# Final norm of a decoder step: two of three inverse roots and a third of the scaled outputs moved into the last down products

## The chip, the cores and the metric

The kernel runs on one core of a Trainium2 chip. The metric is the device time of one execution in microseconds (us), as a median over runs. The engines are TensorE (PE, with PEld its weight loads), VectorE (DVE), ScalarE (ACT), GpSimd (POOL) and SyncE (SP), which run their own instruction streams and meet at semaphores. Transfers (DMA) are issued from SP's or ScalarE's stream and carried out by 16 DMA engines. On-chip memory is SBUF (128 partitions) and, for matmul results, PSUM (8 banks of 2 KB a partition).

## The reference

One inference step of a two-layer decoder trunk with model width 1024: 1024 prompt tokens and 8 sequences of 4 new tokens, together T = 1056 token columns. Layer 0 is a Conformer convolution module, layer 1 stick-breaking attention over a shared K/V; each is followed by a SwiGLU feed-forward block, and at the end stands one RMSNorm. What matters for the change is the end of the last block and the norm:

```python
def rms_norm(x, g):
    xf = x.astype(jnp.float32)
    y = xf * lax.rsqrt(jnp.mean(xf * xf, axis=-1, keepdims=True) + RMS_EPS)
    return (y * g.astype(jnp.float32)).astype(x.dtype)

def swiglu(h, w_gate, w_up, w_down):
    return (jax.nn.silu(h @ w_gate) * (h @ w_up)) @ w_down
...
        xp = xp + swiglu(rms_norm(xp, norm_ffn[l]), ffn_w_gate[l], ffn_w_up[l], ffn_w_down[l])
        xs = xs + swiglu(rms_norm(xs, norm_ffn[l]), ffn_w_gate[l], ffn_w_up[l], ffn_w_down[l])

    y_prompt = rms_norm(xp, final_norm)
    y_sample = rms_norm(xs, final_norm)
```

## The kernel before

The residual stream stays in SBUF as `x`, 128 partitions x 8 channel chunks (`c`, KC = 8) x 1056 tokens in three token groups (`tg`, NTG = 3) of 352 columns (TG). A "tile" below is one chunk of one group, 128 x 352 fp32 numbers. Every fp32 product is made as three products of rounded halves (`wh`/`wl`, `xh`/`xl`, `hh`/`hl`), so a down tile is six matmuls of 352 columns.

The order of work is written out by hand, one stream for each engine, and semaphores say what waits for what. Feed-forward block `f0` belongs to layer 0, `f1` to layer 1. Both are the same code. They run in 11 groups (NG) of 256 hidden channels. For each group TensorE makes gate and up products (L1343), VectorE scales them by the inverse root of the norm (L978), ScalarE and VectorE make the hidden tile, and then TensorE makes 24 down tiles (`down_tile`, L1483) into two PSUM banks in turn, which VectorE adds to `x` (L1145). A down tile waits until the tile two before it has been added (`f.add`).

The down tiles of the last group go group by group (all chunks of token group 0, then 1, then 2) and carry the next norm's statistics with them, tile by tile:
- VectorE adds the tile to `x` (L1159). In `f0` it also makes low halves of earlier tiles (`split_lo`, L972).
- ScalarE squares the new tile of `x` into one of two buffers `sq` (`square`, L699; in `f0` it also makes the high half, L710). Square j waits until addition j-2 has read the buffer.
- GpSimd adds the square to the sum `ssq` of its token group (`sum_squares`, L619). Additions are numbered 0 to 23 below, as tiles and squares are.
- TensorE, when it has made all eight tiles of group 1 or 2, makes the mean over the channels for the group before it (`mean_square`, L1355, a matmul of `ssq` with a constant matrix), "mean 0" and "mean 1". Mean 2 is made behind everything, when GpSimd has made addition 23.

After the last tile of `f1` ScalarE loads the function table for logarithm and exponential (L688) and makes three inverse roots (`inv_rms`, L705 and L707), one for each token group, as exp(-0.5 ln(mean + eps)). VectorE then scales the 24 tiles of `x` in place by the final norm's weights and the root (L1318, a scalar_tensor_tensor with `x` and `rstd`, both in SBUF, as operands). ScalarE issues 24 transfers to the output `y_t`, one for each scaled tile (L948), behind its three roots, and waits for them. SP issues the weight transfers, the last of them (L445) some 85 us before the end, and nothing after them. GpSimd splits the weights into halves (L607, L609) until it begins the sums.

After `f0` the K projection follows at once on TensorE, with mean 2 of that norm behind its second tile.

Of the kernel before, what the change touches and what calls it, by code (L numbers as in the profile page):

```python
# [159 lines left out]
def build(nc, x_t, params, wstream, w_bands, conv_state, cache_kt, cache_v, page_table, bias_row, bias_dec,  # L160
# [274 lines left out]
    def _(sp):  # L435
# [126 lines left out]
        while unit < U_FFN1 + 2:  # L562
            load_unit(unit)
            unit += 1
        load_units(U_FFN1 + 2, UNITS)


    @block.gpsimd
# [117 lines left out]
    def _(act):  # L686
# [97 lines left out]
        def ffn(f, n_next, g_next):  # L784
            def tile(it, jj, cc, parity, tg):

                j = it * 6 + (f.hidden + jj)
                act.wait_ge(f.scaled, it * 12 + (2 * (f.hidden + jj) + 1))
                act.wait_ge(f.mul, j + 2)
                act.activation(sg[:, jj % 2], A[jj % 3][:, 0:TG], ACT.Silu).then_inc(f.silu, 1)  # L790
                act.wait_ge(f.mul, j + 4)
                act.activation(hh[:, 2 * parity + cc, tgs(tg)], B[jj % 3][:, 0:TG], ACT.Copy).then_inc(f.hi, 1)  # L792

            def group(it, parity, jobs=GROUP_JOBS):
                for jj, (cc, tg) in enumerate(jobs):
                    tile(it, jj, cc, parity, tg)

            group(0, 0, FIRST_GROUP_JOBS)
            with act.Fori(0, NG // 2) as it:
                act.wait_ge(f.down, it * 48 + (f.outs + 1))  # L800
                group(it * 2 + 1, 1)
                act.wait_ge(f.down, it * 48 + (f.outs + 25))
                group(it * 2 + 2, 0)
            for tg in range(NTG):
                for c in range(KC):
                    j = tg * KC + c
                    act.wait_ge(f.add, f.outs + 2 + 24 * (NG - 1) + j + 1)
                    if g_next is not None:
                        split_hi(n_next, g_next, c, tg)
                    square(n_next, j, x[:, c, tgs(tg)])  # L810

        act.wait_ge(Glu.dec_saved, 16)
        for n in range(2):
# [125 lines left out]
        ffn(f1, n_fin, None)  # L939


        table(LN_EXP_SET)
        for tg in range(NTG):
            inv_rms(n_fin, tg, B[tg])
        for tg in range(NTG):
            for c in range(KC):
                act.wait_ge(y_ready, tg * KC + c + 1)
                act.dma_start(y_t[c * P:(c + 1) * P, tgs(tg)], x[:, c, tgs(tg)]).then_inc(y_out, 16)  # L948
        act.wait_ge(y_out, 16 * NTG * KC)


    @block.vector
    def _(v):
# [165 lines left out]
                    split_lo(n_ffn0, "g_ffn0", c, tg)  # L1119


        def ffn(f, n, n_next, g_next):
            def group(it, parity, jobs=GROUP_JOBS):
                for jj, (cc, tg) in enumerate(jobs):
# [30 lines left out]
            for tg in range(NTG):  # L1155
                for c in range(KC):
                    j = tg * KC + c
                    v.wait_ge(f.down, f.outs + (NG - 1) * 24 + j + 2)
                    v.tensor_tensor(x[:, c, tgs(tg)], DN[j % 2][:, 0:TG], x[:, c, tgs(tg)], ALU.add)\  # L1159
                     .then_inc(f.add, 1)  # L1160
                    if g_next is not None and 3 * low < 2 * j:
                        split_lo(n_next, g_next, low % KC, low // KC)
                        low += 1
# [148 lines left out]
        for c in range(KC):  # L1312
            split_lo(n_ffn1, "g_ffn1", c, 2)
        ffn(f1, n_ffn1, n_fin, None)
        for tg in range(NTG):
            v.wait_ge(n_fin.rstd, tg + 1)
            for c in range(KC):
                v.scalar_tensor_tensor(out=x[:, c, tgs(tg)], in0=x[:, c, tgs(tg)], scalar=pcol("g_final", c),  # L1318
                                       in1=rstd[:, tgs(tg)], op0=ALU.mult, op1=ALU.mult).then_inc(y_ready, 1)


    @block.tensor
    def _(pe):
# [136 lines left out]
        def ffn(f, first_unit, n_in, n_next, late_norm):  # L1460
# [53 lines left out]
            for tg in range(NTG):  # L1514
                for c in range(KC):
                    release = (tg == 0 and c == 0) or (tg == NTG - 1 and c == KC // 2)
                    down_tile(s0, 0, c, tg, tg * KC + c, NG - 1, release)
                if tg:
                    mean_square(n_next, tg - 1, B[tg - 1], tg * KC)

        ffn(f0, U_FFN0, n_ffn0, n_kv, late_ffn0)

# [261 lines left out]
```

## Time and profile before

| | us |
|---|---|
| median of 3 runs | 2825.0 (2823.93 to 2825.05) |
| profiled execution, its own time | 2822.14 |
| its span, first to last instruction | 2820.4 |
| TensorE busy | 2692.4 (95% of the span) |
| GpSimd busy | 945.0 (34%) |
| VectorE busy | 1242.4 (44%) |
| ScalarE busy | 588.6 (21%) |
| mean granted TensorE clock | 0.971 of full speed |

The span begins with the first instruction and ends with the last. A line of a timeline has the start and the length in us, the engine, the line of the kernel, the operation and its operands, and a count where several are merged; a merged line runs from the first start to the last end. The chain of waits is followed back from the last instruction: at each step to what released it. Start times of both feed-forward blocks are given from the span's start; the last down tiles of `f0` lie at 1194 to 1222 us, those of `f1` at 2777 to 2800 us.

### The profile page before, as it was taken

The page shows a single profiled execution, that of the slowest core. Times are in us where ns is not written, and L with a number is a line of the kernel's source. Part 1 is how long each engine was busy: PE and PEld are TensorE (multiplying, and loading weights), DVE is VectorE, ACT ScalarE, POOL GpSimd, SP SyncE. Part 2 cuts the span into 40 slices and gives each one's busy share as a digit, 9 for nine tenths or more (in the row PEclk, how much of TensorE's full clock was granted, in tenths as well). Part 3 has the DMA queues.
Part 4 walks back from the last instruction along what each step waited for, and adds up shares of the span by engine and source line. Part 5 has one row for each costly group of instructions (what it writes and reads, how often), then busy time and mean ns, then how long its engine had stood idle before and what let it go on. Part 6 is the DMA issues. An engine that isn't in the chain of part 4 may idle for free.

```text
span 2820.4 us, 42901 instructions
## 1 busy us (share of the span) xinstructions
PE 2692.4 (95%) x17140; PEld 2638.9 (94%) x17140; DVE 1242.4 (44%) x2019; ACT 588.6 (21%) x1067; POOL 945.0 (34%) x687
## 2 busy tenths in 40 slices
PE   6999799999999999998998999999999999999997
PEld 6999599999999999998998999999899999999996
DVE  7566554333333333362243888611523333333335
ACT  4000543000000000041023888500210000000002
POOL 3222033222222222362232666504432222222224
PEclk9999899999999999999999999977899999999998
DMA  4334311111111111126236444333211111111111
GB/s 160 96 103 119 107 46 38 45 45 46 45 46 45 45 46 46 46 86 188 81 84 174 111 110 108 102 112 127 68 45 46 45 45 46 45 46 45 46 45 62
DMA packets 119247, 210.77 MB, mean 75 GB/s; under 512 B 33923, under 2 KB 77315, under 8 KB 118820
## 3 DMA queue, kind: packets, MB, share of 16 engines
q1 hardware_dynamic: 88644, 171.64, 20.1%
q10 hardware_dynamic: 30432, 36.62, 4.5%
q8 instruction: 135, 2.21, 0.3%
q14 instruction: 36, 0.29, 0.0%
HBM read 168.84 MB, written 39.39 MB: 74 GB/s over the span
## 4 chain that ended last, share of the span: by engine, by line
PE 83%; DVE 7%; ACT 3%; DMA 3%; ACTq 2%; issue 1%; POOL 1%; DVEq 0%; POOLq 0%; SPq 0%
PE bank L1343 51%; PE bank L1483 16%; PE bank L1589 5%; PE bank L1399 2%; PE bank L1573 2%; DVE xl L972 2%; PE bank L1560 1%; PE bank L1657 1%; DMA k_split<-stage_l 1%; PE bank L1561 1%; ACTq L831 1%; PE bank L1619 1%; DMA q_split<-stage_l 1%; DVE stage L1174 1%; POOL ssq L619 1%
## 5 line engine op out<-in xcount | busy, mean ns | idle before, releaser
L1343 PE MATMUL bank<-xh,wh 128*128 128x352 f32 x3456 | 1139.0, 330 | 45.3 <-DVE xl L972 17.4
L1343 PE MATMUL bank<-xl,wh 128*128 128x352 f32 x3456 | 1123.4, 325 | 0.0
L1343 PE MATMUL bank<-xh,wl 128*128 128x352 f32 x3456 | 1123.3, 325 | 0.0
L1343 PEld LDWEIGHTS bank<-xh,wh 128*128 128x128 f32 x3456 | 661.8, 191 | 57.2 <-issue 35.2
L607 POOL CAST wh<-w_raw 128x1024 fp32r<-128x1024 f32 x180 | 189.9, 1055 | 1551.0 <-PE bank L1343 1348.6
L1343 PEld LDWEIGHTS bank<-xl,wh 128*128 128x128 f32 x3456 | 662.9, 192 | 1.1 <-issue 0.2
L1343 PEld LDWEIGHTS bank<-xh,wl 128*128 128x128 f32 x3456 | 661.3, 191 | 0.0
L978 DVE TENSOR_TENSOR bank<-bank,rstd 128x352 f32<-128x352 f32 x312 | 150.3, 527 | 713.5 <-PE bank L1343 713.5
L609 POOL TENSOR_TENSOR wl<-w_raw,wh 128x1024 fp32r<-128x1024 f32 x180 | 448.3, 2490 | 14.4
L1483 PE MATMUL bank<-hh,wh 128*128 128x352 f32 x1056 | 344.4, 326 | 29.1 <-DVE x L1145 26.6
L1483 PE MATMUL bank<-hl,wh 128*128 128x352 f32 x1056 | 339.5, 321 | 0.0
L1483 PE MATMUL bank<-hh,wl 128*128 128x352 f32 x1056 | 339.0, 321 | 0.0
L1145 DVE TENSOR_TENSOR x<-bank,x 128x352 f32<-128x352 f32 x480 | 249.8, 524 | 198.8 <-PE bank L1483 198.8
L790 ACT ACTIVATE sg<-bank 128x352 f32<-128x352 f32 x132 | 61.5, 466 | 1208.1 <-DVE bank L978 1208.1
L1483 PEld LDWEIGHTS bank<-hh,wh 128*128 128x128 f32 x1056 | 198.2, 188 | 38.1 <-DVE x L1145 32.5
L1483 PEld LDWEIGHTS bank<-hl,wh 128*128 128x128 f32 x1056 | 198.4, 188 | 0.2
L1483 PEld LDWEIGHTS bank<-hh,wl 128*128 128x128 f32 x1056 | 198.1, 188 | 0.0
L1589 PE MATMUL bank<-at_sb,v_sb 128*128 128x128 f32 x1152 | 157.1, 279 | 0.4 <-DVE at_sb L1257 0.4
L1589 PEld LDWEIGHTS bank<-at_sb,v_sb 128*128 128x128 f32 x1152 | 142.6, 192 | 5.5 <-DVE at_sb L1257 0.6
L1174 DVE SCALAR_TENSOR_TENSOR stage<-bank,rstd 128x352 f32<-128x352 f32 x72 | 37.3, 520 | 153.8 <-PE bank L1343 63.5
L699 ACT ACTIVATE sq<-x 128x352 f32<-128x352 f32 x96 | 47.7, 498 | 252.9 <-DVE x L1303 163.3
L1137 DVE TENSOR_TENSOR hl<-bank,hh 128x352 fp32r<-128x352 f32 x132 | 69.3, 525 | 70.3 <-ACT hh L792 70.3
(160 smaller groups left out, 2413.1 us busy)
## 6 DMA issues: line engine op xcount, KB each, us to landing
w_raw<-wstream SPq DMA_DIRECT2D x196, 512.0 KB, 3.5
k_sb<-k_split SPq DMA_DIRECT2D x16, 512.0 KB, 3.6
kp<-cache_kt SPq DMA_DIRECT2D x16, 512.0 KB, 3.4
vp<-cache_v SPq DMA_DIRECT2D x16, 512.0 KB, 3.9
cv<-x_t ACTq DMA_DIRECT2D x3, 1408.0 KB, 13.7
x<-x_t SPq DMA_DIRECT2D x3, 1408.0 KB, 10.7
k_t<-stage ACTq DMA_DIRECT2D x8, 528.0 KB, 3.0
y_t<-x ACTq DMA_DIRECT2D x24, 176.0 KB, 2.0
```

Of the source, the lines that this page charges most:

```text
L607: pool.tensor_copy(wh[:, slot], w_raw[:, r]).then_inc(w_hi, 1)
L609: pool.tensor_tensor(wl[:, slot], w_raw[:, r], wh[:, slot].bitcast(F32), ALU.subtract)\
L790: act.activation(sg[:, jj % 2], A[jj % 3][:, 0:TG], ACT.Silu).then_inc(f.silu, 1)
L972: v.scalar_tensor_tensor(out=xl[:, c, tgs(tg)], in0=x[:, c, tgs(tg)], scalar=pcol(g_name, c), in1=xh[:, c, tgs(tg)].bitcast(F32), op0=ALU. ...
L978: return v.tensor_tensor(bank[:, 0:TG], bank[:, 0:TG], rstd[:, tgs(tg)], ALU.mult)
L1137: v.tensor_tensor(hl[:, slot, tgs(tg)], hidden, hh[:, slot, tgs(tg)].bitcast(F32), ALU.subtract).then_inc(f.lo, 1)
L1145: v.tensor_tensor(x[:, c, tgs(tg)], DN[n % 2][:, 0:TG], x[:, c, tgs(tg)], ALU.add)\
L1174: v.scalar_tensor_tensor(out=stage[:, c % 2, tgs(tg)], in0=banks[j % 6][:, 0:TG], scalar=scale, in1=rstd[:, tgs(tg)], op0=ALU.mult, op1=AL ...
L1343: mm = pe.matmul(out, a[:, slot, w], b[:, k, tgs(tg)], start=(k == 0 and i == 0), stop=(k == KC - 1 and i == 2))
L1399: mm = pe.matmul(DN[half][:, g * MP:(g + 1) * MP], bands[:, half, g * SHIFTS + n].rearrange("p q j -> p (q j)"), u_ph[:, c % 2, half * HAL ...
L1483: mm = pe.matmul(DN[n % 2][:, 0:TG], a[:, s + c // 4, w], b[:, 2 * parity + kk, tgs(tg)], start=first, stop=(kk == 1 and i == 2))
L1589: mm = pe.matmul(out, v_sb[:, seg.low + b, DH * e:DH * e + P], at_sb[:, g % AT_TILES, seg.off + b * P:seg.off + (b + 1) * P], start=(g % P ...
```

## The change

Four things, all at the end of a feed-forward block:
- TensorE: mean 0 and mean 1 stand four tiles earlier, between chunks 3 and 4 of the next token group. This is in both blocks.
- ScalarE, `f1` only: the table load stands ahead of the squares, and roots 0 and 1 stand behind squares 12 and 20. Root 2 stays behind all squares.
- VectorE, `f1` only: the eight scalings of token group 0 stand behind the sums of tiles 16 to 23, one behind each. The other 16 stay behind all sums.
- The 24 output transfers and the wait for them stand on SP instead of ScalarE.

```diff
--- before.py
+++ after.py
@@ -563,6 +563,11 @@
             load_unit(unit)
             unit += 1
         load_units(U_FFN1 + 2, UNITS)
+        for tg in range(NTG):
+            for c in range(KC):
+                sp.wait_ge(y_ready, tg * KC + c + 1)
+                sp.dma_start(y_t[c * P:(c + 1) * P, tgs(tg)], x[:, c, tgs(tg)]).then_inc(y_out, 16)
+        sp.wait_ge(y_out, 16 * NTG * KC)
 
 
     @block.gpsimd
@@ -801,6 +806,8 @@
                 group(it * 2 + 1, 1)
                 act.wait_ge(f.down, it * 48 + (f.outs + 25))
                 group(it * 2 + 2, 0)
+            if g_next is None:
+                table(LN_EXP_SET)
             for tg in range(NTG):
                 for c in range(KC):
                     j = tg * KC + c
@@ -808,6 +815,8 @@
                     if g_next is not None:
                         split_hi(n_next, g_next, c, tg)
                     square(n_next, j, x[:, c, tgs(tg)])
+                    if g_next is None and tg and c == KC // 2:
+                        inv_rms(n_next, tg - 1, B[tg - 1])
 
         act.wait_ge(Glu.dec_saved, 16)
         for n in range(2):
@@ -939,14 +948,7 @@
         ffn(f1, n_fin, None)
 
 
-        table(LN_EXP_SET)
-        for tg in range(NTG):
-            inv_rms(n_fin, tg, B[tg])
-        for tg in range(NTG):
-            for c in range(KC):
-                act.wait_ge(y_ready, tg * KC + c + 1)
-                act.dma_start(y_t[c * P:(c + 1) * P, tgs(tg)], x[:, c, tgs(tg)]).then_inc(y_out, 16)
-        act.wait_ge(y_out, 16 * NTG * KC)
+        inv_rms(n_fin, NTG - 1, B[NTG - 1])
 
 
     @block.vector
@@ -1119,6 +1121,12 @@
                     split_lo(n_ffn0, "g_ffn0", c, tg)
 
 
+        def final_scale(tg, c):
+            if c == 0:
+                v.wait_ge(n_fin.rstd, tg + 1)
+            v.scalar_tensor_tensor(out=x[:, c, tgs(tg)], in0=x[:, c, tgs(tg)], scalar=pcol("g_final", c),
+                                   in1=rstd[:, tgs(tg)], op0=ALU.mult, op1=ALU.mult).then_inc(y_ready, 1)
+
         def ffn(f, n, n_next, g_next):
             def group(it, parity, jobs=GROUP_JOBS):
                 for jj, (cc, tg) in enumerate(jobs):
@@ -1158,6 +1166,8 @@
                     v.wait_ge(f.down, f.outs + (NG - 1) * 24 + j + 2)
                     v.tensor_tensor(x[:, c, tgs(tg)], DN[j % 2][:, 0:TG], x[:, c, tgs(tg)], ALU.add)\
                      .then_inc(f.add, 1)
+                    if g_next is None and tg == NTG - 1:
+                        final_scale(0, c)
                     if g_next is not None and 3 * low < 2 * j:
                         split_lo(n_next, g_next, low % KC, low // KC)
                         low += 1
@@ -1312,11 +1322,9 @@
         for c in range(KC):
             split_lo(n_ffn1, "g_ffn1", c, 2)
         ffn(f1, n_ffn1, n_fin, None)
-        for tg in range(NTG):
-            v.wait_ge(n_fin.rstd, tg + 1)
+        for tg in range(1, NTG):
             for c in range(KC):
-                v.scalar_tensor_tensor(out=x[:, c, tgs(tg)], in0=x[:, c, tgs(tg)], scalar=pcol("g_final", c),
-                                       in1=rstd[:, tgs(tg)], op0=ALU.mult, op1=ALU.mult).then_inc(y_ready, 1)
+                final_scale(tg, c)
 
 
     @block.tensor
@@ -1515,8 +1523,8 @@
                 for c in range(KC):
                     release = (tg == 0 and c == 0) or (tg == NTG - 1 and c == KC // 2)
                     down_tile(s0, 0, c, tg, tg * KC + c, NG - 1, release)
-                if tg:
-                    mean_square(n_next, tg - 1, B[tg - 1], tg * KC)
+                    if tg and c == KC // 2 - 1:
+                        mean_square(n_next, tg - 1, B[tg - 1], tg * KC)
 
         ffn(f0, U_FFN0, n_ffn0, n_kv, late_ffn0)
```

ScalarE from the loop's end in `f1` to the program's end, before. `sq<-x` are the squares, `lnv` and `rstd` the two halves of a root, bank3 to bank5 the means of the three token groups.

```order
L699 ACTIVATE sq<-x 128x352 [waits fin_ssq,ffn_add] x24
L688 ACT_TABLE_LOAD
L705 ACTIVATE lnv<-bank3,eps 128x352 [waits fin_ms]
L707 ACTIVATE rstd<-lnv 128x352 [waits fin_ln]
L705 ACTIVATE lnv<-bank4,eps 128x352 [waits fin_ms,fin_rstd]
L707 ACTIVATE rstd<-lnv 128x352 [waits fin_ln]
L705 ACTIVATE lnv<-bank5,eps 128x352 [waits fin_ms,fin_rstd]
L707 ACTIVATE rstd<-lnv 128x352 [waits fin_ln]
L948 DMA y_t<-x 128x352 [waits y_ready] x24
L1697 UNCONDITIONAL_BRANCH [waits y_out]
```

The same stretch after the change (line numbers are those of the changed kernel):

```order
L693 ACT_TABLE_LOAD
L704 ACTIVATE sq<-x 128x352 [waits fin_ssq,ffn_add] x13
L710 ACTIVATE lnv<-bank3,eps 128x352 [waits fin_ms]
L712 ACTIVATE rstd<-lnv 128x352 [waits fin_ln]
L704 ACTIVATE sq<-x 128x352 [waits fin_ssq,ffn_add] x8
L710 ACTIVATE lnv<-bank4,eps 128x352 [waits fin_ms,fin_rstd]
L712 ACTIVATE rstd<-lnv 128x352 [waits fin_ln]
L704 ACTIVATE sq<-x 128x352 [waits fin_ssq,ffn_add] x3
L710 ACTIVATE lnv<-bank5,eps 128x352 [waits fin_ms,fin_rstd]
L712 ACTIVATE rstd<-lnv 128x352 [waits fin_ln]
L1705 UNCONDITIONAL_BRANCH
```

The table load and two roots have moved ahead of squares 0, 13 and 21, and no transfer is left on this engine.

VectorE's last instructions in `f1`, before. `x<-bank,x` are the sums, `x<-x,par,rstd` the scalings.

```order
L1159 TENSOR_TENSOR x<-bank,x 128x352 [waits ffn_down] x24
L1318 SCALAR_TENSOR_TENSOR x<-x,par,rstd 128x352 [waits fin_rstd]
L1318 SCALAR_TENSOR_TENSOR x<-x,par,rstd 128x352 x7
L1318 SCALAR_TENSOR_TENSOR x<-x,par,rstd 128x352 [waits fin_rstd]
L1318 SCALAR_TENSOR_TENSOR x<-x,par,rstd 128x352 x7
L1318 SCALAR_TENSOR_TENSOR x<-x,par,rstd 128x352 [waits fin_rstd]
L1318 SCALAR_TENSOR_TENSOR x<-x,par,rstd 128x352 x7
```

The same after the change, from the sums of groups 0 and 1; between the fourth row and the sixth the pair of sum and scaling repeats:

```order
L1167 TENSOR_TENSOR x<-bank,x 128x352 [waits ffn_down] x17
L1127 SCALAR_TENSOR_TENSOR x<-x,par,rstd 128x352 [waits fin_rstd]
L1167 TENSOR_TENSOR x<-bank,x 128x352 [waits ffn_down]
L1127 SCALAR_TENSOR_TENSOR x<-x,par,rstd 128x352
...
L1127 SCALAR_TENSOR_TENSOR x<-x,par,rstd 128x352 [waits fin_rstd]
L1127 SCALAR_TENSOR_TENSOR x<-x,par,rstd 128x352 x7
L1127 SCALAR_TENSOR_TENSOR x<-x,par,rstd 128x352 [waits fin_rstd]
L1127 SCALAR_TENSOR_TENSOR x<-x,par,rstd 128x352 x7
```

Eight scalings have moved in between the last eight sums, and the first of them brings the wait for root 0 in front of the sum of tile 17.

## Rows read from the trace of the kernel before

**Rows 1.** the chain of waits, last 45 us: start, length, what

```profile
2778.00 0.96 POOL ssq L619
...
2801.86 0.50 ACT sq L699
2802.37 1.28 ACT L688
...
2804.78 6.54 DVE x L1318 x13
```

**Rows 2.** GpSimd's timeline, last feed-forward: start, length, line, out<-in, count

```profile
2778.00 25.91 POOL L619 TENSOR_TENSOR ssq<-ssq,sq 128x352 f32<-128x352 f32 x24 [21.96 <-ACT sq L699]
...
2793.24 0.94 POOL L619 TENSOR_TENSOR ssq<-ssq,sq 128x352 f32<-128x352 f32 x1
...
2802.98 0.93 POOL L619 TENSOR_TENSOR ssq<-ssq,sq 128x352 f32<-128x352 f32 x1
```

**Rows 3.** VectorE's timeline, last feed-forward; in brackets idle time and releaser

```profile
2792.73 0.53 DVE L1159 TENSOR_TENSOR x<-bank,x 128x352 f32<-128x352 f32 x1 [1.04 <-PE bank L1483]
...
2799.49 0.53 DVE L1159 TENSOR_TENSOR x<-bank,x 128x352 f32<-128x352 f32 x1 [0.44 <-PE bank L1483]
2804.78 11.99 DVE L1318 SCALAR_TENSOR_TENSOR x<-x,par,rstd 128x352 f32<-128x352 f32 x24 [4.76 <-ACT rstd L707]
...
2816.20 0.58 DVE L1318 SCALAR_TENSOR_TENSOR x<-x,par,rstd 128x352 f32<-128x352 f32 x1
```

**Rows 4.** the last output transfer's issue, and landing times of all 24

```profile
2817.99 0.47 ACTq L948 DMA_DIRECT2D y_t<-x  x1
...
DMA to landing us min/median/max: 1.9/2.0/2.0
```

**Rows 5.** ScalarE's timeline, last feed-forward

```profile
2789.93 0.50 ACT L699 ACTIVATE sq<-x 128x352 f32<-128x352 f32 x1 [0.59 <-POOL ssq L619]
2791.02 0.50 ACT L699 ACTIVATE sq<-x 128x352 f32<-128x352 f32 x1 [0.59 <-POOL ssq L619]
...
2805.90 0.56 ACT L705 ACTIVATE lnv<-bank,eps 128x352 f32<-128x352 f32 x1
2806.49 0.50 ACT L707 ACTIVATE rstd<-lnv 128x352 f32<-128x352 f32 x1
```

**Rows 6.** TensorE's timeline, mean 2 of the last norm (two passes)

```profile
2803.96 1.54 PE L1355 MATMUL bank<-ssq,mean_w 128*128 128x352 f32 x2 [3.91 <-POOL ssq L619]
```

**Rows 7.** windows: stretch, length, busy and count by engine, granted clock, DMA

```profile
2803.00:2806.00 3.00, 1.54 (x2) 0.50 (x2) 1.22 (x3) 2.86 (x6) 0.91 (x1) 0.50 0.00 0
1218.00:1222.00 4.00, 3.90 (x24) 3.26 (x22) 3.86 (x6) 3.37 (x8) 3.53 (x4) 1.00 0.00 0
```

**Rows 8.** VectorE's timeline, tail of the first feed-forward

```profile
1210.71 1.25 DVE L972 SCALAR_TENSOR_TENSOR xl<-x,par,xh 128x352 fp32r<-128x352 f32 x1
1211.89 0.51 DVE L1159 TENSOR_TENSOR x<-bank,x 128x352 f32<-128x352 f32 x1
1212.32 0.83 DVE L972 SCALAR_TENSOR_TENSOR xl<-x,par,xh 128x352 fp32r<-128x352 f32 x1
```

**Rows 9.** GpSimd's timeline, tail of the first feed-forward

```profile
1209.44 1.04 POOL L619 TENSOR_TENSOR ssq<-ssq,sq 128x352 f32<-128x352 f32 x1
...
1210.63 0.95 POOL L619 TENSOR_TENSOR ssq<-ssq,sq 128x352 f32<-128x352 f32 x1
...
1216.37 1.05 POOL L619 TENSOR_TENSOR ssq<-ssq,sq 128x352 f32<-128x352 f32 x1
```

**Rows 10.** all additions of squares: durations ns min/median/max, first and last start

```profile
L619 POOL TENSOR_TENSOR ssq<-ssq,sq x48: 922/948/1268, 1198.7 to 2803.0; 128x352 f32<-128x352 f32 x48
```

**Rows 11.** TensorE's timeline, tail of the first feed-forward

```profile
1217.10 0.43 PE L1483 MATMUL bank<-hh,wh 128*128 128x352 f32 x1
...
1221.64 0.75 PE L1355 MATMUL bank<-ssq,mean_w 128*128 128x352 f32 x2
```

**Rows 12.** a transfer issued on SP: durations ns min/median/max

```profile
L452 SPq DMA_DIRECT2D w_band<-w_bands x8: 425/599/602, 1.8 to 251.9; - x8
```

## The prediction, made before the changed kernel ran

> **What bounds the kernel now.** I read the granted clock first (0.971 over the run, so the time is not a clock story), then the chain of waits from its end, then the timelines of each engine over the last 45 us, and last the same stretch of the first feed-forward block, where the operations that the change puts side by side already stand side by side.
>
> TensorE is busy 95% of the span, so over most of the program only TensorE's work counts. The last 43 us are different. The chain [rows 1] leaves TensorE at 2778.0 and follows GpSimd's additions of squares to 2801.9, then the last square on ScalarE, a table load of 1.28, a logarithm and an exponential, and 24 scalings on VectorE. The reader is to see three serial pieces there:
> - GpSimd adds 24 squares in 25.91 us, one every 1.09 [rows 2]; the last starts at 2802.98 and ends at 2803.91. TensorE's 24 down tiles come every 0.96 and their last sum is made at 2799.49 [rows 3]. So GpSimd, not TensorE, is last in the down stage.
> - The 24 scalings stand back to back, 11.99 us, one every 0.495; the last ends at 2816.20 + 0.58 = 2816.78 [rows 3].
> - ScalarE issues the 24 output transfers only after all its roots are done (from 2806.49, beside the last exponential [rows 5]), while the first scaled tile is there at 2804.78 + 0.58 = 2805.4. It stays behind by as much: its last issue starts at 2817.99, 1.2 after the last tile, and the span ends 2.43 later, at 2820.4; landing takes 2.0 of it [rows 4].
>
> The profiled execution took 2822.14 us with a span of 2820.4, so 1.7 us lie around it; it is 2.9 us under the median of 2825.0. I work out a gain on the profiled execution and take it off the median. A measurement of this kernel can tell about 0.2%, 5.65 us, from no change.
>
> **What goes, and at what price.** (1) The table load moves ahead of the squares, where ScalarE has been idle for over 20 us: free, and 1.28 us leave the path between the last square and the first root. That alone is no gain any longer, since the first group's root will be made much earlier. (2) Roots 0 and 1 now stand between squares. A root is 0.56 + 0.50 us plus two gaps of 0.03 [rows 5]. Square 12 ends at 2790.43; the root would end at 2791.54; square 13 then runs to 2792.06 instead of 2791.52, and addition 13 is due at 2778.00 + 13 x 1.09 = 2792.17. It just fits, with 0.0 to 0.1 of stall each time. What hides it is the second squares buffer; without it the price would be 0.5 per root. (3) TensorE's two means move four tiles up. Mean 0 needs addition 7, done at 2778.00 + 7 x 1.09 + 0.94 = 2786.6; tile 12's sum is at 2788.3 (2792.73 less four tiles of 0.95 and the 0.6 of the mean [rows 3]), so TensorE arrives at 2787.3: no wait. Mean 1 needs addition 15, done at 2795.3 to 2795.6, and TensorE arrives at about 2796.0. No wait. The 0.6 of mean 0 falls on tiles 12 to 15, behind which GpSimd is late anyway.
>
> **The scalings of group 0** are the step that costs. Eight of them move out of the last 12 us: 8 x 0.495 = 3.96 saved there if they were free. They now stand beside GpSimd's additions. Both read two operands from SBUF. The first block's tail shows what that does: a scalar_tensor_tensor there, which is 0.58 alone, takes 1.25 and 0.83 [rows 8]; the first of them ends at 1211.96, 0.38 after the GpSimd addition of 1210.63 ends [rows 9], while the sums from PSUM keep their 0.51; and the additions come every 1.19 instead of 1.09 (1209.44 to 1210.63) and last 1.04 instead of 0.94 [rows 9, 2]. So one scaling fits in between two additions, VectorE runs at GpSimd's pace, and each costs GpSimd 0.10.
>
> The Trainium skill, page "SBUF — State Buffer", section "Who interferes with whom", says that a VectorE instruction with two SBUF inputs contends with a GpSimd instruction that reads SBUF, and that the later one blocks fully until the first is done. The trace agrees that VectorE is blocked, but not that the two spans add up: that would be a pitch of 0.94 + 0.58 = 1.52, and the rows show 1.19.
>
> Step by step, with VectorE and GpSimd in that lock from tile 16 (sum at 2792.73, scaling issued at 2793.2, addition 14 at 2793.24):
> - Additions 14 to 23: nine pitches of 1.185 and a last one of 1.04 from 2793.24: end at 2804.9 to 2805.2 (before: 2803.91), so 1.0 to 1.3 lost.
> - VectorE's cycle of sum and scaling is 1.0, under 1.185. Sum 17 at 2794.5, then one per pitch, sum 23 at 2801.6; square 23 is released by addition 21 at 2802.5, so the sums don't delay GpSimd.
> - One scaling per addition: ten are through (all of group 0, two of group 1) 0.38 after the last addition, at 2805.3. Fourteen remain, alone on the port: 14 x 0.495 = 6.93, end at 2812.2.
> - Root 2: mean at 2804.95, 1.54 us [rows 6] (TensorE has been idle for 4 us and the granted clock is 0.50, [rows 7]), 0.1, logarithm and exponential 1.1: 2807.7, or 2808.0 with the later end. The sixteenth scaling is through at 2808.2. So this root is just in time; if late by x, the end is late by x.
>
> **The output transfers.** On SP nothing is queued ahead: the weight transfers are long issued. Group 0 leaves during the down tiles, at one per 1.19. The last fourteen tiles come at 0.495 and the 24 issues in a row on ScalarE stand 0.50 apart, (2817.99 - 2806.49)/23 [rows 4, 5]. So under 0.1 of lag at the end, plus 0.1 for the semaphore, plus the same 2.43 to the end. 2812.2 + 0.2 + 2.43 = 2814.8; 2820.4 - 2814.8 = 5.6. With the other order at tile 16 (the scaling ahead of addition 14, one more scaling through by the end) VectorE ends at 2812.1 and the gain is 5.7. I take 5.6. No trace row has an output tile on SP; the nearest row on SP is a transfer of 164 KB of 1312-byte rows with 0.60 an issue [rows 12], the nearest in form is ScalarE's 0.47 [rows 4], and I take the latter.
>
> **The first block** gets the moved means too. There VectorE sets the pace of the tiles. Mean 1 stands ahead of tile 20 instead of behind tile 23 (1221.64, after which the K projection begins at 1222.2, [rows 11]). It waits for addition 15, 1216.37 + 1.05 = 1217.42 [rows 9], where TensorE had been idle anyway until 1217.10 for VectorE. Tile 20 then starts at 1218.06 instead of 1217.10; four tiles of 0.96 bring the K projection to 1221.9 instead of 1222.2. Mean 0 may lose 0.1 to 0.2 the same way. Bounds: 0.6 gained, if all of it goes into idle time, and 0.5 lost, if neither does. I take 0.2 gained.
>
> Sum: 5.6 + 0.2 = 5.8 us, so 2816.3 for a profiled execution and 2825.0 - 5.8 = 2819.2 for the median. Its own range is 2818.4 to 2820.3.
>
> **Rivals.**
> - Free scalings: GpSimd keeps 1.09. Then the end is set by root 2: 2803.96 + 1.54 + 0.1 + 1.1 = 2806.7, eight scalings (4.05) to 2810.8, + 2.6 = 2813.4; gain 7.0 + 0.2, 2817.8. For it: the scalings alone are 0.58, and output and input lie in other tiles than GpSimd's. Against it: rows 8 and 9.
> - A dearer lock: each scaling comes first and costs the addition a whole one. The longest addition is 1.268 [rows 10], a pitch of 1.41: last end 2793.24 + 9 x 1.41 + 1.27 = 2807.2, + 0.38 or less + 6.93 + 2.6 = 2817.0, gain 3.5, 2821.5. For it: this order is seen where VectorE starts just ahead of GpSimd. Against: with 1.0 of work in a cycle VectorE always finds the addition running. By the rule of the Trainium skill cited above (page "SBUF — State Buffer", section "Who interferes with whom") the pitch would be 1.52 and the gain an estimated 2.4.
> - Slow issue on SP: 0.60 + 0.04 an issue instead of 0.50. The last fourteen fall behind by 14 x (0.64 - 0.495) = 2.0; gain 3.9, 2821.1. For it: rows 12. Against: it was a load behind another transfer, and ScalarE's rows carry nearly the same rows of 1408 bytes.
> - Slower than before: TensorE, stopped at the moved means, has its clock lowered to 1.2 GHz in the first block's tail, where the K projection follows. At 0.50 a tile of 0.96 takes 1.92 [rows 7]. It decides from six tiles' worth (5.8 us) of work at half clock; over 0.2% slower needs twelve, 2831. For it: after 4 us of idle the level is 0.50. Against: in the first block's tail TensorE waits at several tiles now and the row has 1.00 [rows 7].
>
> **Chances.** Forecast 0.62, free scalings 0.10, dearer lock 0.08, slow SP 0.14, slower 0.04, the rest near no change. The forecast lies on the bound of 5.65 itself and is split 0.36 over it to 0.26 under. Faster by over 0.2%: 0.36 + 0.10 + 0.01 = 0.47; slower by over 0.2%: 0.04; within: 0.49. Range 2816.9 to 2822.8: from beyond the free scalings to past the dearer lock.
>
> **What would show it.** In the profile after: scalings of group 0 with a mean of 1.0 to 1.2 us, later ones 0.58; GpSimd's additions with a pitch of 1.09 up to the thirteenth or fourteenth and about 1.18 from there; its last end at 2804.9 to 2805.2 counted on the old times; sum 23 two us later than now; the wait of the third root's scaling under 0.3 us; from the last scaling to the span's end 2.7. Wrong would be: group 0's scalings at 0.58 (then 7 us), additions of 1.2 and more (3.5), SP's issues over 0.5 and a growing lag, a clock under 1.00 at the K projection, or a third root that VectorE waits for by more than 0.5 us.

## The result, and the profile after the change

Timed over 20 runs each on the same chips, the changed kernel took 2816.4 us in the median (2810.8 to 2820.9) and the kernel before 2822.8 (2816.6 to 2828.6). The ratio is 0.9979, with a 95% interval of 0.9971 to 0.9987: 5.9 us faster, between 3.7 and 8.2 (the two medians differ by 6.4). The forecast of a gain of 5.8 us stands on that; the forecast time of 2819.2 and its lower end of 2816.9 do not. The median measured lies 0.5 us under the range.

The profiled execution took 2812.77 us with a span of 2811.0, 9.4 less than the one before. Two numbers split each span: the *body*, from the start to the first sum of the last down products (2776.86 before, 2773.43 after), and the *tail*, from there to the end (43.54 and 37.57). Of the 9.4 us, 3.4 lie in the body and 6.0 in the tail. Offsets "into the tail" below are counted from that first sum.

VectorE in the tail of the changed kernel (start, length, line, operation, count; in brackets the idle time and who ended it):

```profile
2773.43 0.52 DVE L1167 TENSOR_TENSOR x<-bank,x 128x352 f32<-128x352 f32 x1 [0.43 <-PE bank L1491]
...
2789.73 0.58 DVE L1127 SCALAR_TENSOR_TENSOR x<-x,par,rstd 128x352 f32<-128x352 f32 x1
2790.24 0.53 DVE L1167 TENSOR_TENSOR x<-bank,x 128x352 f32<-128x352 f32 x1
2790.68 0.82 DVE L1127 SCALAR_TENSOR_TENSOR x<-x,par,rstd 128x352 f32<-128x352 f32 x1
2791.42 0.51 DVE L1167 TENSOR_TENSOR x<-bank,x 128x352 f32<-128x352 f32 x1
2791.86 0.83 DVE L1127 SCALAR_TENSOR_TENSOR x<-x,par,rstd 128x352 f32<-128x352 f32 x1
...
2794.22 0.52 DVE L1167 TENSOR_TENSOR x<-bank,x 128x352 f32<-128x352 f32 x1 [0.35 <-PE bank L1491]
2794.66 0.57 DVE L1127 SCALAR_TENSOR_TENSOR x<-x,par,rstd 128x352 f32<-128x352 f32 x1
...
2797.98 10.76 DVE L1127 SCALAR_TENSOR_TENSOR x<-x,par,rstd 128x352 f32<-128x352 f32 x17
```

The reader is to see the scalings of group 0 between the sums, and their lengths: 0.82 and 0.83 where GpSimd is in the way, 0.58 and 0.57 at the two places where VectorE came first. The merged last line runs without a gap to 2808.74, so VectorE never waits for root 2. GpSimd beside it:

```profile
2774.57 27.34 POOL L624 TENSOR_TENSOR ssq<-ssq,sq 128x352 f32<-128x352 f32 x24 [21.94 <-ACT sq L704]
...
2789.83 1.29 POOL L624 TENSOR_TENSOR ssq<-ssq,sq 128x352 f32<-128x352 f32 x1
...
2791.26 1.05 POOL L624 TENSOR_TENSOR ssq<-ssq,sq 128x352 f32<-128x352 f32 x1
...
2792.45 1.04 POOL L624 TENSOR_TENSOR ssq<-ssq,sq 128x352 f32<-128x352 f32 x1
...
2794.82 1.22 POOL L624 TENSOR_TENSOR ssq<-ssq,sq 128x352 f32<-128x352 f32 x1
```

24 additions take 27.34 us where they took 25.91 [rows 2]. Beside the scalings they stand 1.19 apart (2791.26 to 2792.45), and 1.43 where a scaling went first (2789.83 to 2791.26, with an addition of 1.29).

ScalarE (a root between two squares, and the last root), then SP's last issue:

```profile
2786.50 0.50 ACT L704 ACTIVATE sq<-x 128x352 f32<-128x352 f32 x1 [0.60 <-POOL ssq L624]
2786.91 0.53 ACT L710 ACTIVATE lnv<-bank,eps 128x352 f32<-128x352 f32 x1
2787.47 0.50 ACT L712 ACTIVATE rstd<-lnv 128x352 f32<-128x352 f32 x1
2787.88 0.48 ACT L704 ACTIVATE sq<-x 128x352 f32<-128x352 f32 x1
...
2803.57 0.55 ACT L710 ACTIVATE lnv<-bank,eps 128x352 f32<-128x352 f32 x1 [3.40 <-PE bank L1363]
...
2808.76 0.37 SPq L569 DMA_DIRECT2D y_t<-x  x1
```

The root fits between the squares, as rows 5 said it would. SP's last issue starts 0.02 after the last scaling and the span ends 2.24 later; before, it started 1.2 after and the span ended 2.41 later (2820.4 - 2817.99 [rows 4]; the prediction has 2.43).

### The profile page after: what moved, and what is told of

Its sections match the earlier page's. It is cut to its first block, busy times and chain, and to the rows that moved or that the text cites. A ratio compares the mean times of both kernels' runs of the same rounds, so it can differ in the third digit from the quotient of the medians.

```text
span 2811.0 us, 42901 instructions
## 1 busy us (share of the span) xinstructions
PE 2691.1 (96%) x17140; PEld 2638.0 (94%) x17140; DVE 1244.4 (44%) x2019; ACT 587.6 (21%) x1067; POOL 946.9 (34%) x687
## 4 chain that ended last, share of the span: by engine, by line
PE 83%; DVE 7%; DMA 3%; ACT 3%; ACTq 2%; issue 1%; POOL 1%; DVEq 0%; POOLq 0%; SPq 0%
PE bank L1351 51%; PE bank L1491 15%; PE bank L1597 5%; PE bank L1407 2%; PE bank L1581 2%; DVE xl L974 1%; PE bank L1665 1%; PE bank L1568 1%; PE bank L1569 1%; DMA k_split<-stage_l 1%; ACTq L840 1%; POOL ssq L624 1%; PE bank L1627 1%; DMA q_split<-stage_l 1%; DVE stage L1184 1%
```

## The experiments

All are read by their profile's tail and, where it matters, by the *first block's step*, from its first late sum (the first sum of `f0`'s last down products) to the first K scaling, VectorE's first scaling of a K product (41.12 before, 41.46 after). These two repeat within 0.06 us for most kernels; the whole time scatters by several us from run to run, as the timed runs above show.

### The level: the kernel before and the changed kernel once more

No edit.

> The kernel before, once more. Two measures are read off every profile here: the body, from the span's start to the first sum of the last down products (2776.9 us before, 2773.4 in the changed kernel), and the tail, from there to the span's end (43.5 and 37.6). Theory: the level of a run is set by the body, which differs from execution to execution by several us through waits for transfers in the first 310 us; so the body here lies anywhere from 2770 to 2782 and the tail is 43.5 again within 0.2. Rival: the 3.4 us that the changed kernel's body was shorter belong to the change, and this body is 2776.9 within 1.

Measured: body 2776.88, tail 43.52, first block's step 41.16.

> The changed kernel, once more. Theory (the body varies, the tail does not): tail 37.6 within 0.2, body anywhere from 2768 to 2780. Rival (the shorter body belongs to the change): body 2773.4 within 1. The first block's step, from its first late sum to the first K scaling, was 41.12 before and 41.46 after; if moving the means costs there, it is 41.4 to 41.5 here and 41.1 in the run of the kernel before.

Measured: body 2772.71, tail 37.59, first block's step 41.48. These two bodies lie near the first two, where the rival had them, and could not decide between the theories. The later runs could: the changed kernel, in its third profile (the last but one run below), had a body of 2783.23 and a tail of 37.57. That is 10.5 us more body than in the second profile, with the same program. So the 3.4 us of the first pair are within the scatter, and the tail is not touched by it.

The body scatters mostly in another place than I had expected. Over twelve profiles the first 350 us differ by 4.7 us, and all of the 3.4 us of the first pair lie there. The stages from the first late sum to the output projection differ by 3.8 us (625.8 to 629.6), and what stands behind the output projection by 0.5 (750.2 to 750.7). The largest part, 12.9 us, is in one stage, the output projection with the decode products (from the first sum of L1303 of the kernel before to its last; L1313 in the changed one). One line of each profile's windows follows (stretch, length, busy and count by engine, granted clock, DMA share, GB/s). The kernel before:

```profile
1820.30:2026.20 205.90, 200.49 (x1124) 192.12 (x1125) 58.23 (x71) 26.98 (x54) 68.53 (x65) 0.78 0.36 123
```

The kernel with the means alone moved:

```profile
1819.60:2019.10 199.50, 193.78 (x1122) 186.12 (x1123) 58.19 (x70) 26.99 (x54) 68.07 (x65) 0.81 0.37 127
```

The changed kernel in its third profile:

```profile
1819.90:2032.30 212.40, 206.85 (x1122) 198.89 (x1123) 57.15 (x70) 26.97 (x54) 67.87 (x65) 0.76 0.35 119
```

The same matmuls take 199.5 to 212.4 us, and the granted clock goes with it, 0.81 to 0.76: length times clock is about 161 us in all three. These are means over stretches at the two levels, 2.4 GHz (1.00) and 1.2 GHz (0.50); in the kernel before, 1823.0 to 1829.0 us has 0.50 and 1816.6 to 1822.6 us has 1.00, with TensorE busy without a gap in both. The changed kernel itself had 202.8, 206.0 and 212.4. None of its instructions in this stage differ from those before. Why the clock is granted differently from one execution to the next is not shown.

### The port: the root read from PSUM

```diff
-            act.activation(rstd[:, tgs(tg)], lnv[:], ACT.Exp, scale=-0.5).then_inc(n.rstd, 1)
+            act.activation(bank[:, 0:TG] if n is n_fin else rstd[:, tgs(tg)], lnv[:], ACT.Exp,
+                           scale=-0.5).then_inc(n.rstd, 1)
...
-                                   in1=rstd[:, tgs(tg)], op0=ALU.mult, op1=ALU.mult).then_inc(y_ready, 1)
+                                   in1=B[tg][:, 0:TG], op0=ALU.mult, op1=ALU.mult).then_inc(y_ready, 1)
```

> The changed kernel with one edit: the exponential of the final norm writes the root into its mean's PSUM bank and the scalings read it from there, so a scaling has one SBUF operand in place of two. Theory (shared SBUF port): GpSimd's additions 14 to 23 go back from 1.17 to 1.09 apart and group 0's scalings from 0.83 and 1.25 to under 0.6; the last addition ends 1.3 us earlier (27.1 after the first sum in place of 28.5) and root 2 then sets the end: 27.1 + 2.7 + 8 x 0.5 + 2.7 = 36.5, 1.1 less than 37.6. Rival (the additions are late for another reason: the roots between ScalarE's squares, or the transfers reading SBUF): additions still 1.17 apart and a tail of 37.4 to 37.6.

Measured: tail 36.21. VectorE, then GpSimd, of this kernel:

```profile
2794.98 0.57 DVE L1128 SCALAR_TENSOR_TENSOR x<-x,par,bank 128x352 f32<-128x352 f32 x1
2795.50 0.53 DVE L1168 TENSOR_TENSOR x<-bank,x 128x352 f32<-128x352 f32 x1
2795.94 0.57 DVE L1128 SCALAR_TENSOR_TENSOR x<-x,par,bank 128x352 f32<-128x352 f32 x1
...
2808.57 4.02 DVE L1128 SCALAR_TENSOR_TENSOR x<-x,par,bank 128x352 f32<-128x352 f32 x8 [1.70 <-ACT bank L712]
```

```profile
2779.82 25.96 POOL L624 TENSOR_TENSOR ssq<-ssq,sq 128x352 f32<-128x352 f32 x24 [21.95 <-ACT sq L704]
```

Every scaling is 0.57 and the 24 additions are back to 25.96 us, though the same scalings stand at the same places, with the same roots between the squares and the same transfers on SP. Only the root has moved: the exponential writes it to PSUM, and the scalings have no second SBUF operand. The rival falls: the contention comes with that operand. With it gone the wait for root 2 appears, 1.70 us, as the prediction's rival of free scalings had it. The price of the contention in the changed kernel is 37.57 - 36.21 = 1.4 us, as far as root 2 lets it be seen.

### The place of group 0's scalings

```diff
-                    if g_next is None and tg == NTG - 1:
-                        final_scale(0, c)
...
-        for tg in range(1, NTG):
+        for tg in range(NTG):
             for c in range(KC):
                 final_scale(tg, c)
```

> The changed kernel with the scalings of group 0 back behind all sums; the roots between the squares and the transfers on SP stay. Theory: additions 1.09 apart until the sums are done, last addition's end at 27.1 to 27.4 after the first sum, and the 24 scalings start when the sums are done, at 23.8: two or three of them beside additions at 1.17, 21 at 0.495, so the last ends at 27.4 + 0.4 + 10.4 = 38.2 and the tail is 40.9: group 0's place in the down stage is worth 3.3 of the 6.0. Rival (the roots and transfers gave nearly all): 38.5 or less.

Measured: tail 40.08. VectorE's last two lines:

```profile
2802.91 0.52 DVE L1167 TENSOR_TENSOR x<-bank,x 128x352 f32<-128x352 f32 x1 [0.44 <-PE bank L1489]
2803.36 13.99 DVE L1127 SCALAR_TENSOR_TENSOR x<-x,par,rstd 128x352 f32<-128x352 f32 x24
```

The scalings start 23.7 into the tail and take 13.99 for 24, where 11.99 is their time alone [rows 3]: the first stand beside GpSimd's last additions. They end 37.7 into the tail and the span 2.35 later. I had expected 38.2 and 2.7, so the 0.8 us of error are half one and half the other. Placing the eight scalings is worth 40.08 - 37.57 = 2.5 us, not 3.3. The other 3.5 of the tail's gain come from the roots and the transfers together.

### The queue of the output transfers

```diff
-        for tg in range(NTG):
-            for c in range(KC):
-                sp.wait_ge(y_ready, tg * KC + c + 1)
-                sp.dma_start(y_t[c * P:(c + 1) * P, tgs(tg)], x[:, c, tgs(tg)]).then_inc(y_out, 16)
-        sp.wait_ge(y_out, 16 * NTG * KC)
...
         inv_rms(n_fin, NTG - 1, B[NTG - 1])
+        for tg in range(NTG):
+            for c in range(KC):
+                act.wait_ge(y_ready, tg * KC + c + 1)
+                act.dma_start(y_t[c * P:(c + 1) * P, tgs(tg)], x[:, c, tgs(tg)]).then_inc(y_out, 16)
+        act.wait_ge(y_out, 16 * NTG * KC)
```

> The changed kernel with the 24 output transfers and their wait back on ScalarE, behind root 2. Theory: the first issue starts with the last exponential, 30.7 us after the first sum, when 12 tiles or more are waiting; at 0.50 an issue (what 24 in a row took before) the last starts at 42.2 and the tail is 44.6, longer than before the change (43.5). If an issue on ScalarE needs only the 0.36 of the first one when nothing is in front of it, the transfers themselves (0.48 each) still set the pace and the tail is 44 or more. Rival (the move to SP brings only the 1.2 us by which ScalarE was behind): 38.8.

Measured: tail 44.15. ScalarE's queue, the last root and the transfers:

```profile
2805.40 0.50 ACT L707 ACTIVATE rstd<-lnv 128x352 f32<-128x352 f32 x1
2805.41 11.97 ACTq L950 DMA_DIRECT2D y_t<-x  x24
```

Without the move to SP the rest of the change makes the tail longer than before, 44.15 against 43.54. The scalings are done 35.3 into the tail, but all 24 issues wait behind root 2 and then take 11.97 us, 0.50 each. The transfers themselves are then close to what the DMA engines carry: their busy share in this stretch is 0.96 (the last number but one).

```profile
2806.00:2817.00 11.00, 0.00 (x0) 0.00 (x0) 4.45 (x9) 0.00 (x0) 0.00 (x0) 0.50 0.96 347
```

My forecast of 44.6 was right in this, and the two edits turn out to depend on each other. Moving the transfers is worth 44.15 - 37.57 = 6.6 us once the roots and scalings stand early. Before the change it could have saved only the 1.2 us by which ScalarE was behind; that last figure is argued from rows 4 and was not run.

### The means

First the changed kernel with the first block's means back behind the eighth tile:

```diff
-                    if tg and c == KC // 2 - 1:
+                    if n_next is n_fin and tg and c == KC // 2 - 1:
                         mean_square(n_next, tg - 1, B[tg - 1], tg * KC)
+                if n_next is not n_fin and tg:
+                    mean_square(n_next, tg - 1, B[tg - 1], tg * KC)
```

> The changed kernel, but in the first feed-forward block the two means stand behind the eighth tile again. Theory: TensorE's stall for GpSimd's additions there (0.25 to 0.45 each) is what lengthened the step from the first late sum to the first K scaling from 41.12 to 41.46; here it is 41.1 and the tail stays at 37.6. Rival: the 0.3 is scatter between executions, and it is 41.4 again or anything from 40.9 to 41.7.

Measured: first block's step 41.14, tail 37.59. Then the kernel before with nothing but the means moved, in both blocks:

```diff
-                if tg:
-                    mean_square(n_next, tg - 1, B[tg - 1], tg * KC)
+                    if tg and c == KC // 2 - 1:
+                        mean_square(n_next, tg - 1, B[tg - 1], tg * KC)
```

> The kernel before with nothing changed but the place of the means, in both blocks. Theory: nothing gained in the tail, 43.5 within 0.2, since GpSimd's additions are last and the roots still wait for all squares; the first block's step is 41.4 to 41.5. Rival: the earlier means alone shorten the tail by their 0.6, to 42.9.

Measured: tail 43.56, first block's step 41.47. So the means alone bring nothing in the tail, and the first block's step is 0.33 longer with them. Over the profiles, the step is 41.46 to 41.48 in seven with the moved means, and 41.12 to 41.18 in four of the five without them. The fifth, the second profile of the further version below, has 41.68. There the granted clock fell from 1.00 to 0.50 (1.2 GHz) in the middle of the first block's tail, TensorE having been busy for 4.1 of the 6.3 us before, and mean 2 came 1.2 us later than in that kernel's first profile:

```profile
1195.70:1202.00 6.30, 4.10 (x25) 3.52 (x24) 4.70 (x7) 2.84 (x7) 5.47 (x5) 1.00 0.28 83
1202.50:1205.50 3.00, 3.00 (x12) 3.00 (x11) 1.62 (x3) 2.41 (x6) 2.71 (x3) 0.50 0.02 5
```

TensorE in the changed kernel waits for GpSimd's sum at both means of the first block:

```profile
1204.66 0.86 PE L1363 MATMUL bank<-ssq,mean_w 128*128 128x352 f32 x2 [0.23 <-POOL ssq L624]
...
1214.00 0.86 PE L1363 MATMUL bank<-ssq,mean_w 128*128 128x352 f32 x2 [0.32 <-POOL ssq L624]
```

The step ends on VectorE, though, and it says nothing yet about TensorE, which runs through its first K products without a wait. The first four K scalings start behind VectorE's own work without a wait for TensorE; the fifth is the first that waits for it. The first late sum, mean 2 of the first block on TensorE, and the first and the fifth K scaling, in the kernel before:

```profile
1194.23 0.53 DVE L1159 TENSOR_TENSOR x<-bank,x 128x352 f32<-128x352 f32 x1 [0.43 <-PE bank L1483]
...
1229.91 0.46 PE L1355 MATMUL bank<-ssq,mean_w 128*128 128x352 f32 x1
...
1235.35 0.51 DVE L1174 SCALAR_TENSOR_TENSOR stage<-bank,rstd 128x352 f32<-128x352 f32 x1
...
1242.21 0.53 DVE L1174 SCALAR_TENSOR_TENSOR stage<-bank,rstd 128x352 f32<-128x352 f32 x1 [0.69 <-PE bank L1343]
```

The same in the changed kernel:

```profile
1190.70 0.52 DVE L1167 TENSOR_TENSOR x<-bank,x 128x352 f32<-128x352 f32 x1 [0.43 <-PE bank L1491]
...
1226.15 0.46 PE L1363 MATMUL bank<-ssq,mean_w 128*128 128x352 f32 x1
...
1232.16 0.51 DVE L1184 SCALAR_TENSOR_TENSOR stage<-bank,rstd 128x352 f32<-128x352 f32 x1
...
1238.59 0.53 DVE L1184 SCALAR_TENSOR_TENSOR stage<-bank,rstd 128x352 f32<-128x352 f32 x1 [0.26 <-PE bank L1351]
```

Counted from the first late sum, mean 2 comes at 35.68 before and 35.45 after, and the fifth K scaling at 47.98 and 47.89. Over the profiles mean 2 comes at 35.64 to 35.72 in the four without moved means (the fifth again left out) and at 35.44 to 35.57 in the seven with them; the fifth K scaling at 47.98 to 48.10 and at 47.86 to 47.90. So with the moved means the first K scaling is 0.33 later, but TensorE is 0.16 earlier in the mean (0.17 by the fifth K scaling). TensorE's next wait comes 136 us after the first late sum and scatters by more than that, so whether the 0.16 reaches the end is not shown.

### A further version

On top of the changed kernel: roots in PSUM and the first block's means back, as above; the squares of the last three tiles are summed by TensorE into mean 2's bank, since GpSimd is last; and group 0's scalings start two tiles earlier. `ON_PE` is 21, the first square that GpSimd leaves out; the edits shown above are not repeated.

```diff
+                    if n is n_fin and j >= ON_PE:
+                        continue
...
-        mean_square(n_fin, NTG - 1, B[NTG - 1], NTG * KC)
+        pe.wait_ge(n_fin.ssq, 2 + ON_PE)
+        pe.matmul(B[2][:, 0:TG], mean_w[:], ssq[:, tgs(2)], start=True, stop=False)
+        for j in range(ON_PE, NTG * KC):
+            pe.wait_ge(n_fin.sq, j + 1)
+            mm = pe.matmul(B[2][:, 0:TG], mean_w[:], sq[:, j % 2], start=False, stop=(j == NTG * KC - 1))
+            mm.then_inc(n_fin.ssq if j < NTG * KC - 1 else n_fin.ms, 1)
...
-                    if g_next is None and tg == NTG - 1:
-                        final_scale(0, c)
+                    if g_next is None and 14 <= j < 22:
+                        final_scale(0, j - 14)
```

> A further version on top of the changed kernel: roots in PSUM, the first block's means back, the squares of the last three tiles summed by TensorE in mean 2's bank instead of by GpSimd, and group 0's scalings behind sums 14 to 21. Theory (port and GpSimd's pace are what is left): addition 20 ends 23.8 after the first sum, mean 2 is complete at 26.4, root 2 at 27.6, and VectorE's 16 scalings behind sum 23 (24.1) end at 32.2 to 32.6; with 2.7 to the end 35.1, 2.5 less than the changed kernel, and a ratio of 0.997 to the kernel before. Rival (TensorE's fp32 passes run at the low clock, 0.95 each, and make mean 2 as late as GpSimd would): 36.5 to 37.5.

Measured: tail 34.42; 10 timed runs, median 2814.6, ratio 0.9976 (0.9960 to 0.9992). VectorE's last lines, and on TensorE the group's sum and the three squares (two passes each):

```profile
2801.86 4.01 DVE L1131 SCALAR_TENSOR_TENSOR x<-x,par,bank 128x352 f32<-128x352 f32 x8
2806.27 4.02 DVE L1131 SCALAR_TENSOR_TENSOR x<-x,par,bank 128x352 f32<-128x352 f32 x8 [0.40 <-ACT bank L715]
```

```profile
2802.13 0.86 PE L1710 MATMUL bank<-ssq,mean_w 128*128 128x352 f32 x2 [0.75 <-POOL ssq L627]
2802.82 2.26 PE L1713 MATMUL bank<-sq,mean_w 128*128 128x352 f32 x6
```

Behind its last sum VectorE waits 0.40 us for root 2 and is otherwise without a gap; what is left at the end is its own 16 scalings. The tail is 3.15 shorter than the changed kernel's, 0.7 better than I expected. The ratio of this first timing fell short of the 0.997 expected, so both kernels were timed once more, beside each other.

> The changed kernel, timed beside the kernel before on one chip. Theory: the tails differ by 5.97 us and the first block by -0.32, so the two differ by 5.6 us, a ratio of 0.9980, with an interval wide enough (0.0008 to 0.0015 to each side) to hold it, since the bodies scatter by several us from run to run. Rival (something beyond tail and first block): a ratio under 0.9970 or over 0.9990.

Measured: tail 37.57, body 2783.23 (the third profile named above); 11 runs, median 2818.0, kernel before 2823.1 over 23 runs, ratio 0.9977 (0.9964 to 0.9990).

> The further version, timed beside the same runs of the kernel before. Theory: its tail is 34.42 against 43.54 and the first block as before, so 9.1 us less than the kernel before, a ratio of 0.9968, and 3.5 less than the changed kernel. Rival: the 0.9976 of its first timing is its true ratio (6.8 us).

Measured: tail 34.36; 12 runs, median 2813.1, ratio 0.9968 (0.9954 to 0.9981). Both ratios are what the tails give, 0.9978 to 0.9979 for the changed kernel (6.0 us, with or without 0.16 of the first block) and 0.9968 for the further version (9.1). The two kernels' intervals overlap, so by whole time alone the further version is not shown to beat the changed one; by the tail, 34.4 against 37.6 in two and three profiles, it does.

## Why the prediction was right or wrong

**The level was the step that failed.** The prediction said that the profiled execution "is 2.9 us under the median of 2825.0" and took its gain off that median, with "its own range" of 2818.4 to 2820.3. Three runs between 2823.9 and 2825.1 looked like a kernel that repeats to 1 us, so the term 2825.0 went into the sum as if it had no error. Over 20 runs the kernel before scatters from 2816.6 to 2828.6 with a median of 2822.8. 2822.8 - 5.8 would have been 2817.0, within the range and 0.6 from the median measured. A sign of it stood in what I had read: a profiled execution 1.8 us below the lowest of three runs. I took it as an offset. By the windows above, the scatter is mostly the clock granted in the output projection; the timed runs agree, as the four of the changed kernel with the highest mean clock, 0.973, took 2810.8 to 2816.0 us and the one with the lowest, 0.968, took 2820.9. The prediction had set the clock aside on its mean of 0.971 ("the time is not a clock story"): it says little about the gain, but much about the level. The range had no term for it. That the gain came close is borne out by the tail. That the range was missed by only 0.5 us is chance: the median of three such runs can lie some 4 us to either side of 2822.8 (an estimate from the 20 runs).

**The scalings beside GpSimd: right, in kind and nearly in size.** Predicted: 1.0 to 1.2 for a scaling, 1.185 between additions, ten scalings through 0.38 after the last addition, the rest at 0.495, the last ended at 2812.2, which is 35.3 into the tail. Measured: 0.57 to 0.83 in group 0 (0.76 in the mean), 1.24 and 1.25 for the three of group 1 that still meet an addition, 1.17 to 1.19 between additions, eleven scalings through (the prediction's other order at tile 16) 0.38 after the last addition, and the last one ended 35.3 into the tail (2808.74 - 2773.43). Only the length of group 0's scalings was too high: VectorE reaches GpSimd's addition late in its course there, behind a sum, and so its own line shows a short wait. The experiment with the root in PSUM shows the cause.

**GpSimd's end** was predicted at 1.0 to 1.3 late and is 1.43 late. A scaling came first twice, not once: at tile 16, and again after mean 1, where VectorE had waited 0.35 and so got ahead of an addition. The additions took 1.29 and 1.22. By the times, that second meeting followed from a wait that the prediction had excluded:

**Mean 1: "No wait" was wrong by a quarter.** Its row in the last block has TensorE waiting for addition 15:

```profile
2792.36 0.56 PE L1363 MATMUL bank<-ssq,mean_w 128*128 128x352 f32 x1 [0.25 <-POOL ssq L624]
```

I had let addition 15 end at 2795.3 to 2795.6 on the old times and TensorE arrive at 2796.0. With the scaling first at tile 16 the addition is 0.2 to 0.3 later. Through the second meeting it may have cost GpSimd's end 0.2 us (an addition of 1.22 in place of 1.04, an estimate).

**Root 2 was just in time**, as predicted: its logarithm starts 30.1 into the tail, the exponential ends at 31.2, and the scaling that needs it starts at 31.3 (34.8 less seven of 0.495). VectorE's line has no gap.

**The output queue** was the small surprise on the good side. Predicted: 0.2 of lag and semaphore plus 2.43, 2.63 together. Measured: 2.26, because the last issue on SP starts 0.02 behind the last scaling, takes 0.37 and not 0.47, and the span ends 2.24 after its start and not 2.41. The slow issue on SP, a rival at 0.14, falls. It was drawn from 8 transfers; the 160 weight transfers of the same queue, in the same trace, had 0.333 in the median:

```profile
L445 SPq DMA_DIRECT2D w_raw<-wstream x160: 332/333/3105, 303.9 to 2732.5; - x160
```

This 0.37 us (2.63 less 2.26) is why the tail gained 6.0 and not 5.6.

**The first block: right on TensorE.** Predicted 0.2 gained, with bounds of 0.6 gained and 0.5 lost; TensorE is 0.16 earlier in the mean, at mean 2 and at the fifth K scaling. The waits for GpSimd, 0.23 and 0.32, came as the prediction placed them: it had mean 1 wait for addition 15 and mean 0 lose a little. What the prediction did not see is VectorE, whose last low halves and first K scaling come 0.33 later. The first block's step ends in that queue, and by it alone the sign would look wrong.

So tail and first block give 5.97 + 0.16 = 6.1 us at most, where the prediction had 5.6 + 0.2. Of the other rivals, the clock did not fall with the moved means: the changed kernel has 1.00 over ten us of the first block's tail,

```profile
1208.00:1218.00 10.00, 9.57 (x56) 8.62 (x55) 8.78 (x15) 8.12 (x17) 8.71 (x10) 1.00 0.00 1
```

and the one profile in which it fell there is of a kernel without them. The dearer lock was seen for two additions, not as a regime. The rule of the Trainium skill (page "SBUF — State Buffer", section "Who interferes with whom"), that a VectorE instruction with two SBUF inputs contends with a GpSimd instruction that reads SBUF, is borne out by the run with the root in PSUM: 25.96 us for 24 additions against 27.34. That the later one blocks fully for the whole length of the other is not what the rows show: the two lengths of 0.94 and 0.58 alternate at 1.19.

## What to carry to other kernels

A serial tail is shortened only if all of its links are moved: here early scalings with late issues were worth less than nothing (44.15), and the transfers' queue gave 6.6 us with them. That it would have given about 1.2 alone is argued and was not run. When a VectorE instruction is moved beside GpSimd's work, count its SBUF operands first; one of them in PSUM took the contention away. And before a time is forecast in absolute terms, ask how the kernel scatters between runs: a ratio, or a stage cut out of the profile, was good to 0.4 us where the level was off by 2.2. When a stage is cut out, take its end on the engine that sets the pace: the first K scaling on VectorE came 0.33 later while TensorE was 0.16 earlier.

## What the runs showed of the hardware that I had not expected

The granted clock of one stage differs from execution to execution of one program: 0.76 to 0.81 in the output projection with its decode products of 8 columns, 199.5 to 212.4 us long, while the last feed-forward block behind it repeats within 0.5 us. An output issue on SP took 0.33 to 0.37 us where the same transfer took 0.46 to 0.47 in a row on ScalarE. The first of the row on ScalarE, with none in front of it, took 0.36, in the kernel before and in the one with the transfers back on ScalarE, and on SP the issues grew from 0.33 to 0.37 when the tiles came every 0.5 us. That speaks for what stands in front, and not the queue, as the cause; it was not tested by itself.
